# Broadcasting the inverse norms from 12 and 10 partitions instead of 128 zero-filled ones

### Which function is being tuned?

```python
def rms_norm(x, g):
    xf = x.astype(jnp.float32)
    y = xf * lax.rsqrt(jnp.mean(xf * xf, axis=-1, keepdims=True) + EPS)
    return (y * g.astype(jnp.float32)).astype(x.dtype)
...
    q = rms_norm(q.reshape(bsz, L, A_HEADS, A_HEAD_DIM), q_g)      # even layer
    k = rms_norm(k.reshape(bsz, L, A_KV_HEADS, A_HEAD_DIM), k_g)
...
    q = rms_norm(q.reshape(bsz, L, C_HEADS, C_HEAD_DIM), q_g)      # odd layer
    k = rms_norm(k.reshape(bsz, L, C_KV_HEADS, C_HEAD_DIM), k_g)
```

### Which lines change?

`inv` gets 12 partitions in the even layer and 10 in the odd one. The identity column of each broadcast is cut to the same rows, so that the matmul contracts over 12 or 10 partitions. The two zero fills, the semaphore of the second one and ScalarE's wait on it are gone. The addresses of `inv` and of everything else stay.

```diff
--- before.py
+++ after.py
@@ -476,7 +476,7 @@
                 self.v = place("a_v", 12, [P, T, 2 * AD])
                 self.ga = place("a_gate", 14, [P, 4, S])
                 self.att_hi, self.att_lo = place("att_hi", 0, [P, 4, S], F32R), place("att_lo", 14, [P, 4, S], F32R)
-                self.sq, self.inv = place("a_squares", 14, [P, 2, S]), place("a_inverse", 18, [P, S])
+                self.sq, self.inv = place("a_squares", 14, [P, 2, S]), place("a_inverse", 18, [12, S])
                 self.u = place("a_u", 22, [P, 4, S])
                 self.bt = place("s_bt", 30, [P, 4, 2, S])
                 self.ca = place("s_ca", 46, [P, 5, 2, S])
@@ -585,7 +585,6 @@
 
             def gpsimd(self, pool):
                 pool.memset(self.ca[:, :, :, :], 0.0)
-                pool.memset(self.inv[:, :], 0.0)
                 pool.memset(self.bb[:, :, :], 0.0).then_inc(self.zeroed, 1)
 
             def tensor(self, pe):
@@ -671,7 +670,7 @@
                     if i >= 2:
                         pe.wait_ge(self.spread_free, i - 1)
                     for e in range(2):
-                        row = ident[:, 2 * i + e:2 * i + e + 1].to_broadcast([P, 64])
+                        row = ident[0:12, 2 * i + e:2 * i + e + 1].to_broadcast([12, 64])
                         mm = pe.matmul(ps[64 * e:64 * e + 64, 3 + 4 * (i % 2), :], row, self.inv[:, :], start=True, stop=True)
                     mm.then_inc(self.spread, 1)
 
@@ -903,7 +902,7 @@
                 act.wait_ge(self.t_made, 1)
                 act.activation(self.tm[:, :, :, :], ps[:, 7, :].rearrange("p (k d n) -> p k d n", k=4, d=4), ACT.Copy).then_inc(self.t_ready, 1)
                 act.wait_ge(self.sq_summed, 6)
-                act.activation(self.inv[0:12, :], ps[0:12, 3, :], ACT.Sqrt, bias=eps_col[0:12, 0:1]).then_inc(self.root_ready, 1)
+                act.activation(self.inv[:, :], ps[0:12, 3, :], ACT.Sqrt, bias=eps_col[0:12, 0:1]).then_inc(self.root_ready, 1)
                 act.wait_ge(self.spread, 6)
                 for i in range(4):
                     evacuate(19 + i, self.ga[:, i, :], ACT.Silu)
@@ -1131,7 +1130,7 @@
                 dve.wait_ge(self.c_spread, 10)
                 chunk_states(0)
                 dve.wait_ge(self.root_ready, 1)
-                dve.reciprocal(self.inv[0:12, :], self.inv[0:12, :]).then_inc(self.inv_ready, 1)
+                dve.reciprocal(self.inv[:, :], self.inv[:, :]).then_inc(self.inv_ready, 1)
                 for i in range(6):
                     head_scale(i)
                 chunk_states(1)
@@ -1245,7 +1244,7 @@
                 self.qi, self.ki = place("qi", 38, [P, 4, S]), place("ki", 46, [P, S])
                 self.raw_wi = place("raw_wi", 48, [P, S])
                 self.qk = place("od_qk", 50, [P, 10, S])
-                self.sq, self.inv = place("od_squares", 70, [P, 2, S]), place("od_inverse", 74, [P, S])
+                self.sq, self.inv = place("od_squares", 70, [P, 2, S]), place("od_inverse", 74, [10, S])
                 self.seen, self.score = place("seen", 76, [P, 4, S]), place("score", 84, [P, 9 * P])
                 self.top, self.wi = place("top", 88.5, [P, 8]), place("wi", 88.75, [P, T, IH])
                 self.causal, self.ident_b = place("od_causal", 89, [P, S]), place("od_ident_b", 91, [P, P], BF16)
@@ -1262,7 +1261,7 @@
                 self.scored, self.logged, self.expd, self.scaled = (sem("o_" + n) for n in ("scored", "logged", "expd", "scaled"))
                 self.turned, self.copied, self.summed, self.freed, self.gated = (
                     sem("o_" + n) for n in ("turned", "copied", "summed", "freed", "gated"))
-                self.out_hi, self.zeroed = sem("o_out_hi"), sem("o_zeroed")
+                self.out_hi = sem("o_out_hi")
 
                 b = []
                 for slot in range(2):
@@ -1363,7 +1362,7 @@
                         pe.wait_ge(self.seen_ready, 24)
                     if i >= 4:
                         pe.wait_ge(self.spread_free, i - 3)
-                    pe.matmul(ps[:, 4 + i % 4, :], ident[:, i:i + 1].to_broadcast([P, P]), self.inv[:, :],
+                    pe.matmul(ps[:, 4 + i % 4, :], ident[0:10, i:i + 1].to_broadcast([10, P]), self.inv[:, :],
                               start=True, stop=True).then_inc(self.spread, 1)
 
                 self.seam.tensor(pe, w_od_qi, (4, 5, 6, 7))
@@ -1494,8 +1493,7 @@
                         square(i)
                 evacuate(self.v_unit, self.v[:, 0:2, :].rearrange("p t d -> p (t d)"))
                 act.wait_ge(self.sq_summed, 10)
-                act.wait_ge(self.zeroed, 1)
-                act.activation(self.inv[0:10, :], ps[0:10, 3, :], ACT.Sqrt, bias=eps_col[0:10, 0:1]).then_inc(self.root_ready, 1)
+                act.activation(self.inv[:, :], ps[0:10, 3, :], ACT.Sqrt, bias=eps_col[0:10, 0:1]).then_inc(self.root_ready, 1)
                 evacuate(self.v_unit + 1, self.v[:, 2:4, :].rearrange("p t d -> p (t d)"))
                 for i in range(4):
                     evacuate(self.gate_unit + i, self.gate[:, i, :], ACT.Silu)
@@ -1541,7 +1539,6 @@
                 self.seam.vector(dve)
                 dve.wait_ge(self.evacuated, 1)
                 dve.tensor_copy(self.ident_b[:, :], ident[:, :])
-                dve.memset(self.inv[:, :], 0.0).then_inc(self.zeroed, 1)
                 dve.wait_ge(self.causal_in, 16)
                 dve.wait_ge(self.wi_ready, 1)
 
@@ -1579,7 +1576,7 @@
                         rank(2)
                 rank(len(rounds))
                 dve.wait_ge(self.root_ready, 1)
-                dve.reciprocal(self.inv[0:10, :], self.inv[0:10, :]).then_inc(self.inv_ready, 1)
+                dve.reciprocal(self.inv[:, :], self.inv[:, :]).then_inc(self.inv_ready, 1)
                 for i in range(10):
                     x, gain = self.qk[:, i, :], C_OK if i < 2 else C_OQ
                     dve.wait_ge(self.spread, i + 1)
```

### What does the profiler show before the change?

How to read it: one execution, slowest core, us unless ns; L and a number is a source line. 1 busy time by engine, 2 the same in 40 slices (tenths; PEclk the granted TensorE clock), 3 DMA queues, 4 the chain that set the end, 5 groups by cost and what they waited for, 6 DMA issues and landing times.

```text
span 1891.4 us, 24474 instructions
## 1 busy us (share of the span) xinstructions
PE 1796.2 (95%) x9592; PEld 1419.1 (75%) x9596; DVE 956.9 (51%) x1918; ACT 514.1 (27%) x1144; POOL 1024.6 (54%) x1061
## 2 busy tenths in 40 slices
PE   7787999998988899999999999999999999999998
PEld 6565668766656796777988888888677798888886
DVE  5749664388453135543466046524566256603652
ACT  3430462231351234442311012112444231101111
POOL 7315155654143674334676677657334377667762
PEclk9889999998997999999999999999999999999999
DMA  6121311312122232212332333222211233324321
GB/s 180 34 68 45 112 45 55 124 57 78 39 62 88 86 94 64 67 46 67 88 109 97 94 89 111 84 84 90 68 45 46 67 89 101 106 84 111 90 85 60
DMA packets 173058, 151.68 MB, mean 80 GB/s; under 512 B 9304, under 2 KB 148056, under 8 KB 172944
## 3 DMA queue, kind: packets, MB, share of 16 engines
q1 hardware_dynamic: 172400, 149.69, 25.8%
q10 hardware_dynamic: 544, 0.44, 0.1%
HBM read 147.97 MB, written 2.14 MB: 79 GB/s over the span
## 4 chain that ended last, share of the span: by engine, by line
PE 66%; POOL 1%; DVE 1%; ACT 1%; issue 0%; DVEq 0%; POOLq 0%
PE ps L278 58%; PE ps L1949 2%; PE ps L1982 2%; PE ps L1967 2%; POOL w_lo L131 1%; PE ps L346 1%; PE ps L1955 1%; PE ps L1925 1%; POOL w_hi L127 0%; DVE mix_L L2090 0%; DVE cum L2127 0%; DVE m_lo L1772 0%; ACT mix_k L2042 0%; DVE m_hi L1769 0%; DVE cum L2130 0%
## 5 line engine op out<-in xcount | busy, mean ns | idle before, releaser
L127 POOL TENSOR_SCALAR w_hi<-w_raw 128x512 fp32r<-128x512 f32 x522 | 312.9, 626 | 800.8 <-PE ps L278 736.3
L131 POOL TENSOR_TENSOR w_lo<-w_raw,w_hi 128x512 fp32r<-128x512 f32 x522 | 696.4, 1365 | 11.2
L278 PE MATMUL ps<-x_hi,w_hi 128*128 128x512 f32 (+1 forms) x1456 | 540.0, 371 | 2.5 <-ACT a_q L836 1.4
L278 PE MATMUL ps<-x_lo,w_hi 128*128 128x512 f32 (+1 forms) x1456 | 529.2, 363 | 0.0
L278 PE MATMUL ps<-x_hi,w_lo 128*128 128x512 f32 (+1 forms) x1456 | 529.0, 363 | 0.0
L278 PEld LDWEIGHTS ps<-x_hi,w_hi 128*128 128x128 f32 x1456 | 276.8, 190 | 72.6 <-issue 24.7
L278 PEld LDWEIGHTS ps<-x_hi,w_lo 128*128 128x128 f32 x1456 | 276.6, 190 | 44.1
L278 PEld LDWEIGHTS ps<-x_lo,w_hi 128*128 128x128 f32 x1456 | 277.0, 190 | 40.7 <-issue 0.5
L2243 DVE SCALAR_TENSOR_TENSOR ffn_cv<-ps,col,ffn_cv 128x510 f32<-128x510 f32 (+1 forms) x176 | 131.8, 749 | 192.5 <-ACT ffn_cv L2221 187.8
L2221 ACT ACTIVATE ffn_cv<-ps,col 128x512 f32<-128x512 f32 x88 | 63.7, 775 | 500.2 <-PE ps L278 500.2
L306 DVE TENSOR_TENSOR h<-h,ps 128x512 f32<-128x512 f32 x64 | 43.9, 687 | 278.4 <-PE ps L278 278.3
(11 more groups left out here) (321 smaller groups left out, 2408.9 us busy)
## 6 DMA issues: line engine op xcount, KB each, us to landing
w_raw<-w_up SPq DMA_DIRECT2D x88, 512.0 KB, 5.1
w_raw<-w_down SPq DMA_DIRECT2D x16, 1024.0 KB, 5.0
w_raw<-od_w_in SPq DMA_DIRECT2D x12, 1024.0 KB, 5.2
w_raw<-w_in_fox SPq DMA_DIRECT2D x10, 1024.0 KB, 5.3
w_raw<-w_in_dil SPq DMA_DIRECT2D x10, 1024.0 KB, 5.1
w_raw<-ev_w_in SPq DMA_DIRECT2D x8, 1024.0 KB, 7.6
w_raw<-w_out SPq DMA_DIRECT2D x8, 1024.0 KB, 5.1
w_raw<-w_down SPq DMA_DIRECT2D x8, 768.0 KB, 4.4
```

The lines of the kernel that those rows point to most:

```text
L127: ins = pool.tensor_scalar(hi[:, c:min(c + PIECE, size)], raw[:, c:min(c + PIECE, size)], 1.0, 1.0, ALU.mult, ALU.mult)
L131: ins = pool.tensor_tensor(lo[:, c:min(c + PIECE, size)], raw[:, c:min(c + PIECE, size)], hi[:, c:min(c + PIECE, size)].bitcast(F32), ALU. ...
L278: mm = pe.matmul(o, l, r, start=start and i == 0, stop=stop and i == 2)
```

### How long did it take before?

| | |
|---|---|
| time, median of 3 | 1893.15 us (1891.89 to 1893.19) |
| the profiled execution | 1893.19 us, span 1891.4 us, mean granted clock 0.976 |
| TensorE matmul busy | 1796.2 us, 95% |
| TensorE weight load busy | 1419.1 us, 75% |
| VectorE busy | 956.9 us, 51% |
| ScalarE busy | 514.1 us, 27% |
| GpSimd busy | 1024.6 us, 54% |

### What did the forecast say?

The prediction took TensorE time to set the pace in both edited layers, with TensorE stopping there for other engines. Its four terms summed to 0 us, give or take some tenths, giving 1893.0 us, range 1889.8 to 1896.0 us.

### What happened to the run time?

The kernel now needs 0.68% more time.

| | before | after |
|---|---|---|
| time, median of 4 | 1892.52 us (1891.07 to 1893.19) | 1905.83 us (1902.51 to 1907.15) |
| ratio | | 1.0068, 95% interval 1.0051 to 1.0086 |
| the profiled execution | 1893.19 us, span 1891.4 us | 1902.85 us, span 1901.0 us |
| mean granted clock | 0.976 | 0.970 |
| TensorE matmul busy | 1796.2 us | 1808.3 us |

The change costs 13.3 us by the medians. The profiled execution after lies at the lower end of its runs and that before at the upper end of its own, so the two traces show 9.7 us of it.

The account below looks back on a forecast made before the run.

Parts of the forecast that it names:

- The fills: Zero fills in the even layer (GpSimd, 0.52 us) and odd layer (VectorE, 0.48 us), inside waits: removal worth 0.0 us.
- The dropped wait: ScalarE's wait for the fill, met some 90 us before the square root: its removal adds nothing to the sum.
- Square root and reciprocal: Both layers, before the broadcasts: same 12 or 10 partitions as before, 0 us; the 3.3 us reciprocal stays.
- The broadcasts: 44 matmul passes in both layers, contracting over 12 or 10 rows instead of 128: no gain, at most 0.1 us.
- The way to slower: Odd layer: 10-row passes fail to restore the clock; 25 passes behind 5.6 us longer, second set 2.6 us; 1901 us, chance 0.07.

### Why was the prediction wrong?

The main cause: the narrowed broadcasts cost TensorE its clock. With the matmuls narrowed alone, both fills and the wait kept, the kernel took 1903.84 us against 1892.26 us, 11.6 us more, beside 13.3 us for the whole change. The broadcasts are no slower as such; the clock under them and under the dense work behind them is 0.50 instead of 1.00 for some 10 us in the even layer and about 14 us more than before in the odd one.

**The fills: right.** I said that both zero fills lie inside waits of their engines and that their 1.0 us is worth nothing at the end. With the matmuls narrowed, removing or keeping them separates 1905.83 us from 1903.84 us, with ranges that overlap (1902.51 to 1907.15 and 1902.37 to 1904.40 us): no gain from removing them.

**The dropped wait: right.** I said that ScalarE's wait for the second fill had been met long before; with it kept the loss is there all the same.

**Square root and reciprocal: right.** I took them to cost the same, as they work on the same partitions. The reciprocal takes 3.34 us in the odd layer in both kernels, on 10 partitions each time.

**The broadcasts: this step failed.** I took a pass over 10 or 12 rows to cost what one over 128 rows costs, from 592 ns for 128 rows and 599 ns for another form of 32 rows, so I put them at nothing in a sum of 0 us. At one clock that holds: the shortest pass takes 587 ns after and 591 ns before. The Trainium skill, page "TensorE: Matmul & The Clock Gate", section "Why this matters for your kernels", has a lone matmul over 32 rows take as long as one over 128. The two numbers here, for 10 and 128 rows, agree with it. But the duration of a pass is the cost of an operation at a given clock, and the change acted on the clock. The 32-row passes I compared with run side by side on different rows, in groups of four, so their speed said nothing on what a lone narrow pass does to the clock. The median pass of the odd layer went from 592 to 948 ns.

**The way to slower: the right mechanism at 7% of the chances, and too small.** I wrote that if passes with 10 live rows did not bring the clock back, the dense passes behind the first set would take 5.6 us longer and the second set 2.6 us, 1901 us in all. In the profiled execution the dense unit took 2.4 us longer and the second set 1.7 us, because the clock returned late rather than never. (The 2.6 us was also too little for what it supposed: the second set took 4.7 us at the full clock, and at half of it would have taken about as much again.) What I left out weighed more: the first set itself (1.0 us), the even layer (4.65 us on the spot, 3.3 us net at the odd layer's reciprocal), where the clock was at 1.00 when the broadcasts began and fell under them, and the dense unit behind the second set (1.8 us), where it fell again. I had thought only of a clock that fails to rise, and not of one that falls in an engine that never stops. The low chance was the real mistake: the profile showed that the clock was low at the start of the odd layer's broadcasts and had to be earned back there by exactly the passes that the change thinned out, and no row that I had read showed that thin passes would do it.

**What shows that it is the rows.** The Trainium skill, page "TensorE: Matmul & The Clock Gate", section "What's actually happening", says that the clock is set by how busy TensorE has lately been. The trace agrees where the clock is low at the end of 7.6 us without a matmul. It differs where "busy" is read as time under way: TensorE was busy for 4.00 of 4.00 us in two windows in a row of the even layer and was granted 0.50, while the kernel before, busy for as long in the same place, was granted 1.00. Here the measurement decides. Five more results say what differs. From the same start, 138.12 us, after the same 1.67 us without a matmul, the even layer's broadcasts lost the clock with 12 rows and kept it with 128. In the old kernel 116 or 118 of the 128 rows held zeros, and the clock held in the even layer and came back after 6 us in the odd one, so rows of zeros serve as well. With 64 rows, 52 or 54 of them zeros, the loss was 7.6 us, less than 11.6 us, and the odd layer's second set kept its clock. At the full clock the passes of that set start equally far apart over 128, 64 and 10 rows, 0.43 us from one to the next, so the engine is not fed more slowly. And with the odd layer's broadcasts interleaved with dense pieces, 128 rows cost nothing (ratio 1.0001) and 10 rows 5.6 us (ratio 1.0033), in the same order of work.

**What stays open.** Narrowed alone, the even layer costs 2.1 us and the odd layer 5.3 us, together 4.2 us less than both at once (11.6 us). Traces show that a shifted start changes when the clock returns (in one, the odd layer's first set over 128 rows took 4.7 instead of 6.1 us) and that even 128 rows by 64 columns lost the clock for some 3 us in one execution, but one profile for each kernel does not account for the whole gap. Whether the narrower weights or the narrower moving operand matters was not tried, nor how the loss runs between 64 and 128 rows.

### What carries over to other kernels?

Cutting the contraction of a matmul to its live partitions saved no time on TensorE here, where it stood alone, and cost its clock: zero rows are not waste if they keep passes at full height. Be most wary where TensorE comes out of an idle stretch, or where several such passes stand together. The place to look is the granted clock of short windows in and behind them, since much of the loss falls on neighbours. When a change touches the shape of matmuls, price it at both clocks and ask which passes bring the clock back.

### What did the runs show of the hardware that was not expected?

- The granted clock fell from 1.00 to 0.50 within 2 us of a start of 12-row passes, with TensorE busy the whole time (4.00 of 4.00 us at 0.50), and stayed there for some 10 us.
- In one execution with 10-row broadcasts, each followed by dense passes over 128 rows, the clock stayed at 0.50 for 19.5 us after an idle stretch; with 128 rows in the same order it was back after 5.7 us.
- In one execution passes of 64 rows by 128 columns kept a full clock (the second set) but did not restore a low one (the first set), and passes of 64 rows by 64 columns lost it. Even 128 rows by 64 columns lost it for some 3 us in one execution, and kept it in three others.
